# Expert layer of a two-block network on one Trainium2 core: the residual put into zeroed accumulators by products with the identity

### What does this kernel compute?

```python
x = x + memory_cross_attention(h, mem_n, xa_w_q[l], xa_w_k[l], xa_w_v[l], xa_w_o[l])
h = rms_norm(x, norm_ffn_g[l])
x = x + hierarchical_moe(h, router_group_w[l], ...)
...
return rms_norm(x, final_norm_g)
```

### Which lines change?

The accumulators are zeroed whole after unit 1 of the projection, by four products of zeros. `turn_tokens` then no longer transposes into banks 4 to 7, but adds the product of the block with the identity onto banks 0 to 3, the accumulators themselves. So the residual is in them before the experts scatter onto them, and neither the copies into `x_tok` nor the additions at the end are there any more. Since banks 0 to 3 are taken from then on, the projection's units go to banks 4 to 7. The eight products of zeros in the routing stay in number, but write bank 5 (`stay_busy`). The router's first product waits only for unit 4 to have been added. The memset of the zeros stands earlier on VectorE. At the end, the squares and the last products read the banks; one quarter is copied into SBUF for VectorE's own square.

```diff
-        h_tok, x_tok = three(area(0, 2048), TT), three(area(2048, 2048), TT)
-        x_turned = [bank[b][:] for b in range(4, 8)]
+        h_tok = three(area(0, 2048), TT)
+        x_turned = [bank[b][:] for b in range(4)]
...
-            return bank[SECOND.index((what, i)) % 4]
+            return bank[SECOND.index((what, i)) % 4 + (4 if what == "xo" else 0)]
...
-            copy_turned(0)
...
-            copy_turned(1)
...
+            act.wait_ge(S("round_done0"), n)
             for tt in range(TT):
-                act.wait_ge(S("x5_ready"), base("x5_ready") + tt + 1)
-                act.activation(hg_spent[:, tt * 512:(tt + 1) * 512], x5[:, tt, 0:512], ACT.Square, accum_out=fin_part[:, tt:tt + 1]).then_inc(S("part5_ready"), 1)
+                act.activation(hg_spent[:, tt * 512:(tt + 1) * 512], bank[2 * tt][:], ACT.Square, accum_out=fin_part[:, tt:tt + 1]).then_inc(S("part5_ready"), 1)
...
+            act.wait_ge(S("round_done1"), n)
+            act.activation(hg_spent[:, 512:1024], bank[3][:], ACT.Square, accum_out=ss5[:, 1:2]).then_inc(S("ss5_ready"), 1)
...
-                    last = nc.tensor.transpose(bank[4 + 2 * tt + k // 4][:, (k % 4) * P:(k % 4 + 1) * P], Xv[:, k, tt * P:(tt + 1) * P], ident)
+                    last = nc.tensor.matmul(x_turned[2 * tt + k // 4][:, (k % 4) * P:(k % 4 + 1) * P], Xv[:, k, tt * P:(tt + 1) * P], ident,
+                                            start=False, stop=False, skip_group_check=True)
...
                 if k == 0:
-                    pe.wait_ge(S("x_tok_ready"), 2)
-                    pe.wait_ge(S("h_tok_ready"), base("h_tok_ready") + 1)
+                    pe.wait_ge(S("x4_ready"), base("x4_ready") + 5)
...
                 outputs(i)
+                if i == 1:
+                    pe.wait_ge(S("zeros5_ready"), 1)
+                    for b in range(4):
+                        nc.tensor.matmul(bank[b][:], zeros[:, 0:P], zeros, start=True, stop=False, skip_group_check=True)
                 turn_tokens(i - 1)
...
-            def add_zeros(b, first=False):
-                nc.tensor.matmul(bank[b][:], zeros[:, 0:P], zeros, start=first, stop=False, skip_group_check=True)
+            def stay_busy():
+                nc.tensor.matmul(bank[5][:], zeros[:, 0:P], zeros, start=True, stop=True)
...
-            pe.wait_ge(S("x_tok_ready"), 4)
+            pe.wait_ge(S("ss5_tok"), 4)
...
             x_normalise(3)
+            dve.memset(zeros, 0.0).then_inc(S("zeros5_ready"), 1)
...
-                if i == 1:
-                    dve.memset(zeros, 0.0).then_inc(S("zeros5_ready"), 1)
...
-            dve.wait_ge(S("x_tok_ready"), 4)
-            dve.tensor_tensor(h_tok[:, 1, 512:], x_tok[:, 1, 512:], ffn_g[:, 512:], ALU.mult).then_inc(S("h_tok_ready"), 1)
+            dve.wait_ge(S("ss5_tok"), 4)
+            dve.tensor_tensor(h_tok[:, 1, 512:], x_turned[3], ffn_g[:, 512:], ALU.mult).then_inc(S("h_tok_ready"), 1)
...
-            for half in range(2):
-                dve.wait_ge(S(f"round_done{half}"), n)
-                for tt in range(TT):
-                    h_ = slice(half * 512, (half + 1) * 512)
-                    dve.tensor_tensor(x5[:, tt, h_], bank[2 * tt + half][:], x_tok[:, tt, h_], ALU.add).then_inc(S("x5_ready"), 1)
...
+            dve.wait_ge(S("round_done1"), n)
+            link(dve.tensor_copy(x5[:, 0, 512:1024], bank[1][:]))
+            dve.scalar_tensor_tensor(silu, x5[:, 0, 512:1024], 1.0, x5[:, 0, 512:1024], ALU.mult, ALU.mult, accum_out=ss5[:, 0:1]).then_inc(S("ss5_first"), 1)
...
-                dve.scalar_tensor_tensor(x5[:, tt, :], x5[:, tt, :], ri5[:, tt:tt + 1], fin_g, ALU.mult, ALU.mult).then_inc(S("out_ready"), 1)
+                for half in range(2):
+                    h_ = slice(half * 512, (half + 1) * 512)
+                    ins = dve.scalar_tensor_tensor(x5[:, tt, h_], bank[2 * tt + half][:], ri5[:, tt:tt + 1], fin_g[:, h_], ALU.mult, ALU.mult)
+                ins.then_inc(S("out_ready"), 1)
```

More of the change, by code:

```diff
@@ L1107, in _ @@
                 else:
-                    act.wait_ge(S("x5_ready"), base("x5_ready") + tt + 3)
-                    act.activation(hg_spent[:, tt * 512:(tt + 1) * 512], x5[:, tt, 512:1024], ACT.Square, accum_out=ss5[:, tt:tt + 1]).then_inc(S("ss5_ready"), 1)
                     act.wait_ge(S("ss5_ready"), base("ss5_ready") + 1)
@@ L1833, in _ @@
                 route(k)
-            def add_zeros(b, first=False):
-                nc.tensor.matmul(bank[b][:], zeros[:, 0:P], zeros, start=first, stop=False, skip_group_check=True)
+            def stay_busy():
+                nc.tensor.matmul(bank[5][:], zeros[:, 0:P], zeros, start=True, stop=True)
             pe.wait_ge(S("zeros5_ready"), 1)
             for b in range(4):
-                add_zeros(b, first=True)
+                stay_busy()
                 if b == 0:
@@ L1844, in _ @@
                     last.then_inc(S("logits_turned"), 1)
-            add_zeros(0)
-            add_zeros(1)
+            stay_busy()
+            stay_busy()
             pe.wait_ge(S("chosen_ready"), base("chosen_ready") + 1)
@@ L1854, in _ @@
             nc.tensor.matmul(bank[4][:, 64:96], ones, chosen[:, 1, :], start=False, stop=True).then_inc(S("places_mm"), 1)
-            add_zeros(2)
-            add_zeros(3)
+            stay_busy()
+            stay_busy()
             pe.wait_ge(S("h_tok_ready"), base("h_tok_ready") + 3)
-            pe.wait_ge(S("x_tok_ready"), 4)
+            pe.wait_ge(S("ss5_tok"), 4)
             def gather(q):
@@ L2536, in _ @@
                 if i == 5:
-                    dve.wait_ge(S("x_tok_ready"), 2)
+                    dve.wait_ge(S("ss5_tok"), 2)
                     dve.wait_ge(S("router_in"), 48)
@@ L2666, in _ @@
                 middle(q0 + 15, 15, moved=r + 1)
-            for half in range(2):
-                dve.wait_ge(S(f"round_done{half}"), n)
-                for tt in range(TT):
-                    h_ = slice(half * 512, (half + 1) * 512)
-                    dve.tensor_tensor(x5[:, tt, h_], bank[2 * tt + half][:], x_tok[:, tt, h_], ALU.add).then_inc(S("x5_ready"), 1)
-                    if (half, tt) == (1, 0):
-                        dve.wait_ge(S("x5_ready"), base("x5_ready") + 3)
-                        dve.scalar_tensor_tensor(silu, x5[:, 0, h_], 1.0, x5[:, 0, h_], ALU.mult, ALU.mult,
-                                                 accum_out=ss5[:, 0:1]).then_inc(S("ss5_first"), 1)
+            dve.wait_ge(S("round_done1"), n)
+            link(dve.tensor_copy(x5[:, 0, 512:1024], bank[1][:]))
+            dve.scalar_tensor_tensor(silu, x5[:, 0, 512:1024], 1.0, x5[:, 0, 512:1024], ALU.mult, ALU.mult, accum_out=ss5[:, 0:1]).then_inc(S("ss5_first"), 1)
             dve.wait_ge(S("final_in"), base("final_in") + 16)
```

4 lines of the change are left out of this document (removed).

### What does the profiler show before the change?

How to read it: one execution, slowest core, us unless ns; L and a number is a source line. 1 busy time by engine, 2 the same in 40 slices (tenths; PEclk the granted TensorE clock), 3 DMA queues, 4 the chain that set the end, 5 groups by cost and what they waited for, 6 DMA issues and landing times.

```text
span 1676.6 us, 21665 instructions
## 1 busy us (share of the span) xinstructions
PE 1421.9 (85%) x8072; PEld 863.0 (51%) x8072; DVE 945.7 (56%) x2122; ACT 615.0 (37%) x1456; POOL 303.4 (18%) x277
## 2 busy tenths in 40 slices
PE   5999867868777767676776999999999999999997
PEld 4586744534332333233332889899744444545443
DVE  4798588666667676677764778675432212121213
ACT  3234458354445444444443137644321111111111
POOL 0100034334444434444451000000000000000000
PEclk8999999989987887888887999999999999999999
DMA  9772189999999999999998534343799999999996
GB/s 395 275 257 108 39 322 390 399 416 425 412 401 403 426 412 398 426 427 426 423 418 368 187 130 151 104 174 139 304 377 426 426 427 427 427 427 427 427 426 276
DMA packets 80014, 572.08 MB, mean 341 GB/s; under 512 B 9136, under 2 KB 9392, under 8 KB 11184
## 3 DMA queue, kind: packets, MB, share of 16 engines
q1 hardware_dynamic: 40608, 284.55, 41.8%
q0 software_dynamic: 39312, 286.28, 41.7%
HBM read 569.75 MB, written 1.05 MB: 340 GB/s over the span
## 4 chain that ended last, share of the span: by engine, by line
PE 52%; DMA 16%; DVE 11%; SPq 11%; ACT 6%; issue 3%; POOL 1%; POOLq 0%; DVEq 0%; ACTq 0%
DMA big<-in_peer_dram,misc 13%; PE bank L1879 11%; SPq L512 10%; PE bank L1443 7%; PE bank L1667 4%; DVE big L2221 4%; PE bank L1198 3%; PE bank L1388 3%; PE bank L1866 2%; PE bank L1625 2%; PE bank L1629 2%; DMA big<-in_moe_far_up_dram 2%; PE bank L1621 1%; POOL big L620 1%; DMA ring<-in_first_dram 1%
## 5 line engine op out<-in xcount | busy, mean ns | idle before, releaser
L1443 PE MATMUL bank<-big 128*64 128x512 f32 x1024 | 307.5, 731 | 182.7 <-ACT big L813 181.3
L620 POOL DMA_INDIRECT big<-in_peer_dram,misc x256 | 293.9, 1148 | 480.8 <-PE bank L1443 343.7
L1443 PEld LDWEIGHTS bank<-big 128*64 128x64 f32 x1024 | 71.4, 155 | 348.2 <-ACT big L813 239.9
L2221 DVE SCALAR_TENSOR_TENSOR big<-big 128x1024 f32<-128x1024 f32 x128 | 155.8, 1225 | 100.1 <-DMA big<-in_peer_dram,misc 99.4
L2221 DVE SCALAR_TENSOR_TENSOR big<-big,misc 128x1024 f32<-128x1024 f32 x128 | 155.0, 1223 | 75.4 <-DMA big<-in_peer_dram,misc 74.8
L807 ACT ACTIVATE misc<-misc 128x1 f32<-128x1 f32 x256 | 51.4, 201 | 259.0 <-DVE big L2221 254.3
L1879 PE MATMUL bank<-big 128*64 128x512 f32 x640 | 140.2, 593 | 4.2 <-DMA big<-in_moe_far_up_dram 2.7
L2658 DVE SCALAR_TENSOR_TENSOR big_parts<-bank,misc,big_parts 128x512 fp32r<-128x512 f32 x32 | 22.5, 746 | 160.0 <-ACT big_parts L1087 160.0
L2648 DVE TENSOR_TENSOR misc<-misc,bank 128x512 f32<-128x512 f32 x16 | 11.0, 688 | 165.8 <-PE bank L1879 165.8
L1879 PEld LDWEIGHTS bank<-big 128*64 128x64 f32 x640 | 45.7, 137 | 96.0 <-issue 88.7
L813 ACT ACTIVATE big<-misc 128x64 f32<-128x64 f32 x256 | 89.1, 348 | 8.3
(11 more groups left out here) (483 smaller groups left out, 2575.1 us busy)
## 6 DMA issues: line engine op xcount, KB each, us to landing
big<-in_moe_down_dram SPq DMA_DIRECT2D x40, 1024.0 KB, 23.6
big<-in_moe_gate_dram SPq DMA_DIRECT2D x40, 1024.0 KB, 25.5
ring<-in_second_dram SPq DMA_DIRECT2D x36, 1024.0 KB
ring<-in_first_dram SPq DMA_DIRECT2D x33, 1024.0 KB
big<-in_moe_far_up_dram SPq DMA_DIRECT2D x20, 1024.0 KB, 22.6
big<-in_moe_up_dram SPq DMA_DIRECT2D x20, 1024.0 KB, 21.0
misc<-in_mod_rest_dram POOLq DMA_DIRECT2D x16, 1024.0 KB, 6.8
ring<-in_moe_gate_dram SPq DMA_DIRECT2D x12, 1024.0 KB, 21.5
```

Source lines behind the costliest of these rows:

```text
L620: pool.indirect_dma_start(out=gathered[b % GATHERS], out_offset=None, in_=t["peer"], in_offset=bass.IndirectOffsetOnAxis(ap=rows[:, b % 32 ...
L1443: last = nc.tensor.matmul(bank[2 * tt + half][HALF * g:HALF * (g + 1), :], diag[:, b % DIAGS, :], gathered[b % GATHERS][:, a:a + 512], sta ...
L2221: dve.scalar_tensor_tensor(u, u, 1.0, x_pairs[b // (BLOCKS // 2)][:, b % 2, :], ALU.mult, ALU.mult, accum_out=dots[:, b % 32:b % 32 + 1]). ...
```

### How fast was the old version?

| | |
|---|---|
| median of three runs | 1677.5 us (1673.25 to 1677.7) |
| the profiled execution: its time | 1678.44 us |
| the profiled execution: its span | 1676.6 us |
| busy: PE, PEld, DVE, ACT, POOL | 85%, 51%, 56%, 37%, 18% of the span |
| transfers | 572.08 MB, 341 GB/s in the mean |

### Did it help?

New time over old: 1.0033, so close to no change.

The changed kernel takes **1679.54 us** (median of nine runs, 1671.62 to 1682.16), the kernel before 1674.11 in its nine runs (1669.22 to 1677.7). The ratio is 1.0033, with a 95% interval of 1.0017 to 1.0048: a little slower, on the edge of the 0.3% that the prediction called the limit. The forecast of +3.6 us lies inside that interval (+2.8 to +8.0 us). In absolute terms the forecast was 1681.1 us, worked from the 1677.5 us of three runs; nine runs of the kernel before gave 1674.11. So the time came out 1.6 us under that number, while the difference of the two medians, +5.4 us, came out 1.8 us above the forecast difference. The two profiled executions, though, differ by only 0.9 us in span, 1677.5 against 1676.6. The trace has to say why.

What follows compares the result with a forecast made beforehand. The prediction took the final transfer stream, started by the first gate product, as the bound: 3.44 + 1.38 + 0.4 - 1.5 = +3.7, tail -0.1, sum +3.6 us, so 1681.1 us against the 1677.5 median; range 1676.5 to 1684.8.

Steps and rivals of the forecast that it cites:

- The bound: Last 440 us: one unbroken transfer stream; shifting the first gate product moves its start and the end one for one.
- Zeroing, +3.44: Four zero products after projection unit 1: eight records of 0.43 us, all on the path, 3.44 us slower.
- Turns as products, +1.38 and +0.4: Identity products for transposes: pair 0.45 for 0.22 us; six pairs inside the projection +1.38, seventh and eighth together +0.4.
- dear product: Rival at the turns: an identity product costs four turns, adding 0.66 us per pair; 1684.6 us; chance 0.10.
- The router's hole, -1.5: Before the router's first product: without the wait on bank 4, TensorE's idle gap goes, saving 1.5 us.
- the hole stays open: Rival before the router's products: something else holds them or unit 7, so +5.1 us, 1682.6; chance 0.09.
- The other edits, at nothing: Ahead of the experts: earlier memset, projection's new banks, ScalarE's copies gone, VectorE reading PSUM; each costs nothing.
- The tail, -0.1: After the last scatter: earlier first final product, dearer final pairs (1.41 us each); -0.1 us, between -0.35 and +0.25.
- The stream's length, taken as unchanged: Final transfer stream: starts later with the first gate product, then runs at 427 GB/s as before; no added time.
- The marks in absolute time: Signs expected in the changed profile: first gate product at about 1233.2, first load of the stream at about 1236.9.

Runs made afterwards that it cites:

- experiment 3: Changed kernel with sixteen zero products after unit 1 instead of four: 1690.14 us, ratio 1.0093 to the kernel before.
- experiment 1: Changed kernel without its four zero products; the first identity product on each bank starts it instead: 1675.43 us, ratio 0.9994 to the kernel before.
- experiment 2: Changed kernel without zero products, tokens turned onto the accumulators by float32 transposes instead of identity products: 1672.68 us, ratio 0.9981 to the kernel before.
- experiment 4: Kernel before with router logits in bank 0, the first router product waiting only for unit 4's addition: 1672.72 us, ratio 0.9985.
- experiment 5: Changed kernel with the old waits put back before the router's first product, copies still absent: 1680.43 us in one run, kernel before 1675.21.
- experiment 7: Changed kernel measured once more, unchanged: 1678.93 us in 12 runs, ratio 1.0021 to the kernel before.
- experiment 9: Kernel before with its last four zero products cut into sixteen, matching the changed kernel's TensorE instruction count: 1678.9 us in one run, kernel before 1673.48.
- experiment 10: Changed kernel with its last two fillers (zero products in the routing) cut into halves, two products more: 1681.14 us in one run, kernel before 1673.48.
- experiment 6: Changed kernel without the eight filler products of zeros in the routing: 1680.41 us in one run.

### Why was the prediction right, and where not?

*The bound.* That the last 440 us are one stream, and that the first gate product moves it one for one, was right: experiment 3 moved the stream's start by 10.30 us for 10.31 of way, and the end with it.

*Zeroing, +3.44.* Right: 3.43 in the chain, 3.44 as the difference of two ways (experiment 1).

*Turns as products, +1.38 and +0.4.* Right: 1.87 by experiment 2. Pairs inside the projection went from 0.22 to 0.45 (+0.23 each, as worked out). At the eighth it is 0.66 in place of 0.38, +0.28 for a forecast of 0.23. The **dear product** is refuted, since it would have made a pair 0.88. The Trainium skill, "TensorE: Matmul & The Clock Gate" (Terms), has the transpose mode four times faster for float32; the rows show twice (0.22 against 0.45), and the rows decide.

*The router's hole, -1.5.* The number was right (1.44 by experiment 4, and the issue step is gone). The reason in the text, "without the wait", was only half of it: in the changed kernel the same wait would cost 0.17 (experiment 5), since the copies that made it long are gone and TensorE comes later. The rival "the hole stays open" is refuted: the chain has none.

*The other edits, at nothing.* Way: +3.86 measured for +3.7. With the measured terms, 3.44 + 1.87 - 1.44 = +3.87, nothing is left over.

*The tail, -0.1.* Right, -0.11, and by its steps: final pairs of 1.41, the first one started 2.49 us after the start of the last scatter product, for 2.85 before. The mark in the text, "within 2.4 to 2.6 us of the end of the scatter", holds from the start of that product; from its end it is 2.10, as the working before it had it.

*The stream's length, taken as unchanged.* This term was missing: +0.90 to +0.96. A change that adds instructions moves the fetch of code against the transfers, and here the packet fell on the first load after a standstill. Nothing in the profile of before pointed to it but the packet's own place, 7.7 us behind that load, and a count of the instructions added. It is the one term of the sum that failed; the prediction had the transfers stand still before the stream and then run as before. With it the change costs 3.86 + 0.93 - 0.11 = +4.7 us, between the +5.4 of the first nine runs each and the +3.7 of the second comparison (1678.93 against 1675.21).

*The marks in absolute time.* "First gate product at about 1233.2, first load at about 1236.9" was wrong: 1229.64 and 1233.34. The distances were right, the start was 3.72 us earlier for a reason that is no part of the change. The forecast should have been stated from a mark just ahead of the change. That the absolute time, 1681.1 forecast and 1679.54 measured, came out so near is in part luck: the kernel before was taken 3.4 us too slow from its three runs, and the change was taken too cheap by about 1 us (by the parts) to 2 us (by the medians). The forecast's spread has a slip as well: its lower ends add up to +2.45, not +2.6.

### What carries over to other kernels?

To seed an accumulator with a residual, let the first write onto each bank start it, and keep the transpose mode: zeroing ahead and products with the identity cost 5.3 us here, which the closed hole and the shorter tail (1.44 and 0.11) didn't pay for. The same idea without both is 1.6 us faster than the kernel before by the parts of the profiles, and nearly all of that is the hole, which moving the router's logits to another bank closes by itself (experiment 4). Before removing a copy or an addition, see in the chain whether it is on the path at all. Compare single profiles from a mark just before the change, since upstream scatter (8 us here) can hide or feign the effect.

### What did the runs show of the hardware that was not expected?

Where a packet of instruction code (q8, 0.02 MB) started 0.01 (experiment 7), 0.07 (experiment 9) and 0.11 us (the changed kernel) behind the first load after a standstill of the transfers, the stream was 0.9 to 1.3 us longer. At 0.09 ahead (experiment 5), 0.83 ahead (experiment 10), 2.4 ahead (experiment 3) or 4.8 to 7.7 behind (the others) it cost nothing. One profile sets the near boundary, so its exact place should be taken with care. Two kernels that differ by a few instructions can so differ by a microsecond, with no cause in their work. In experiment 6 the granted clock fell from 0.98 to 0.50 of full speed behind a stretch in which TensorE was busy for 0.28 of 5 us, and it was still 0.50 over the 5 us of the gather in which TensorE was busy throughout (1225 to 1230).
